# Stage A's running maxima: copied to all partitions by DMA within SBUF instead of by products with a table

## The diff under test

The rows go from `gate` to all 128 partitions by four transfers within SBUF, each of one row of 256 numbers, issued from POOL's queue once the maxima are ready. They land in `hid` and `sil`, which are not otherwise in use there. `a_dist` reads them from there and no longer waits for the scores; `a_prob` now does. The third product of `a_scores` is gone, and so is the table: 512 columns of the array of constants, in SBUF and in the load that fills it. Semaphore `decay_loaded` becomes `a_tables_loaded`, counted up by the decay table and then by the four rows.

```diff
-for _name, _n in (("ident", P), ("ones", P), ("sel", AH * P), ("zT", S), ("nrmw", 4), ("inv", BROT // 2), ("maskA", S),
+for _name, _n in (("ident", P), ("ones", P), ("zT", S), ("nrmw", 4), ("inv", BROT // 2), ("maskA", S),
...
-    sel = np.zeros((AH, AH, P))
-    for h in range(AH):
-        sel[h, h] = 1.0
-    put("sel", sel)
...
-        sel = C("sel").rearrange("p (h m) -> p h m", h=AH)
+
+        top = [(hid, sil)[h // 2][:, h % 2, :] for h in range(AH)]
...
             pool.wait_ge(raw_loaded[4], loaded(RING + 4))
-            nc.gpsimd.dma_start(A_dec, D["decay"]).then_inc(sem("decay_loaded"), 16)
+            nc.gpsimd.dma_start(A_dec, D["decay"]).then_inc(sem("a_tables_loaded"), 16)
             nc.gpsimd.dma_start(posi[:, :], D["positions"][0].rearrange("(t p) -> p t", p=P), allow_slow_non_contiguous=True)\
                 .then_inc(sem("pos_loaded"), 16)
+
+            pool.wait_ge(sem("a_tables_loaded"), 16)
+            pool.wait_ge(sem("g_m"), 1)
+            for h in range(AH):
+                nc.gpsimd.dma_start(top[h], gate[h:h + 1, 6, :].unsqueeze(1).to_broadcast([1, P, S])).then_inc(sem("a_tables_loaded"), 16)
...
-            dve.wait_ge(sem("decay_loaded"), 16)
+            dve.wait_ge(sem("a_tables_loaded"), 16)
...
             def a_dist(h):
 
-                dve.wait_ge(sem("a_scores"), h + 1)
+                dve.wait_ge(sem("a_tables_loaded"), 16 + 16 * AH)
                 dve.wait_ge(sem("am_ready"), 1)
                 if h >= 2:
                     dve.wait_ge(sem("a_p_ready"), h - 1)
-                mb = ps[4 + h % 2]
+                mb = top[h]
...
             def a_prob(h):
 
+                dve.wait_ge(sem("a_scores"), h + 1)
                 dve.wait_ge(sem("a_e_ready"), h + 1)
...
                 mm(ps[6 + h % 2][:, 0:S], A_kT[:, h, 0:P], A_qT[:, h, :], start=True, stop=True)
-                mm(ps[6 + h % 2][:, S:384], A_kT[:, h, P:S], A_qT[:, h, P:S], start=True, stop=True)
-                mm(ps[4 + h % 2][:, 0:S], sel[0:4, h, :], gate[:, 6, :], start=True, stop=True)\
+                mm(ps[6 + h % 2][:, S:384], A_kT[:, h, P:S], A_qT[:, h, P:S], start=True, stop=True)\
                     .then_inc(sem("a_scores"), 1)
```

## The computation

```python
def mlstm_mixer(u, w_in, b_gates, g_out, w_out):
    ...
    q, k, v, o, gl = jnp.split(u @ w_in, [sq, 2 * sq, 2 * sq + sv, 2 * sq + 2 * sv], axis=-1)
    gl = gl.astype(F32) + b_gates.astype(F32)
    log_i = gl[..., :h]
    log_f = jax.nn.log_sigmoid(gl[..., h:])
    ...
    def step(carry, xs):
        c_st, n_st, m_st = carry
        qc, kc, vc, ic, fc = xs
        bcum = jnp.cumsum(fc, axis=-1)
        btot = bcum[..., -1]
        dmat = jnp.where(causal, bcum[..., :, None] - bcum[..., None, :] + ic[..., None, :], -jnp.inf)
        inter = bcum + m_st[..., None]
        m_t = jnp.maximum(inter, jnp.max(dmat, axis=-1))
        w_intra = jnp.exp(dmat - m_t[..., None])
        w_inter = jnp.exp(inter - m_t)
        qk = jnp.einsum('bhtd,bhsd->bhts', qc, kc) * w_intra
        num = jnp.einsum('bhts,bhsv->bhtv', qk, vc) + w_inter[..., None] * jnp.einsum('bhvd,bhtd->bhtv', c_st, qc)
        ...
```

## Baseline

| what | value |
| --- | --- |
| time, median of 3 runs | 1043.7 us (1043.46 to 1043.88) |
| the profiled execution, its own time | 1045.74 us |
| its span, first to last instruction | 1043.9 us |
| mean granted TensorE clock | 0.998 |
| busy: TensorE products, VectorE, ScalarE, POOL | 1035.0 us (99%), 843.2 us (81%), 593.9 us (57%), 21.6 us (2%) |
| from HBM | 181.03 MB, 174 GB/s over the span |

### Its profile

The page is one execution under the profiler, slowest core; times in us unless marked ns, Lnnn a source line. Parts: engine busy times, 40 slices in busy tenths (PEclk is TensorE's granted clock), DMA queues, the critical chain, the costliest instruction groups (busy, mean ns, idle before and its releaser), DMA issues.

```text
span 1043.9 us, 13327 instructions
## 1 busy us (share of the span) xinstructions
PE 1035.0 (99%) x4884; PEld 842.5 (81%) x4884; DVE 843.2 (81%) x1366; ACT 593.9 (57%) x897; POOL 21.6 (2%) x30
## 2 busy tenths in 40 slices
PE   9999999999999999999999999999999999999998
PEld 7777778888888888788888888887777888888887
DVE  5887889688777987896987788989978878878784
ACT  5845464565645656654656564538656446465562
POOL 3021000000000000000000000000000000000000
PEclk9999999999999999999999999999999999999999
DMA  8863378373365543683742654444443467739243
GB/s 242 256 194 101 120 229 286 125 257 112 117 206 182 181 142 126 217 281 119 248 160 80 224 171 130 146 159 147 157 161 127 150 190 258 245 122 301 85 152 108
DMA packets 135706, 182.97 MB, mean 175 GB/s; under 512 B 12588, under 2 KB 82730, under 8 KB 135514
## 3 DMA queue, kind: packets, MB, share of 16 engines
q1 hardware_dynamic: 134130, 178.36, 53.0%
q0 software_dynamic: 1104, 3.21, 1.5%
q10 hardware_dynamic: 408, 0.56, 0.2%
HBM read 181.03 MB, written 1.05 MB: 174 GB/s over the span
## 4 chain that ended last, share of the span: by engine, by line
PE 90%; DVE 5%; ACT 2%; SPq 1%; DMA 1%; issue 1%; DVEq 0%
PE ps L2162 13%; PE ps L2167 13%; PE ps L2163 13%; PE ps L2179 7%; PE ps L2180 7%; PE ps L2184 7%; PE ps L2302 4%; PE ps L2304 4%; PE ps L2307 4%; PE ps L2145 3%; PE ps L2147 3%; PE ps L2146 3%; DVE wlo L1169 1%; PE ps L2252 1%; PE ps L2235 1%; DMA raw<-in_a_w_in 1%
## 5 line engine op out<-in xcount | busy, mean ns | idle before, releaser
L1169 DVE TENSOR_TENSOR wlo<-raw,whi 128x1024 fp32r<-128x1024 f32 (+1 forms) x290 | 349.3, 1230 | 35.8 <-ACT whi L625 34.4
L625 ACT ACTIVATE whi<-raw 128x1024 fp32r<-128x1024 f32 (+1 forms) x290 | 295.6, 1053 | 116.1 <-DMA raw<-in_ffn_w_in 33.7
L2162 PE MATMUL ps<-whi,ath 128*128 128x512 f32 (+1 forms) x688 | 274.5, 400 | 2.3 <-ACT whi L625 0.7
L2163 PE MATMUL ps<-whi,atl 128*128 128x512 f32 (+1 forms) x688 | 266.4, 388 | 0.0
L2167 PE MATMUL ps<-wlo,ath 128*128 128x512 f32 (+1 forms) x688 | 182.9, 388 | 0.0
L2162 PEld LDWEIGHTS ps<-whi,ath 128*128 128x128 f32 x688 | 129.3, 188 | 35.7 <-issue 6.0
L2167 PEld LDWEIGHTS ps<-wlo,ath 128*128 128x128 f32 x688 | 128.2, 188 | 27.3 <-DVE wlo L1169 0.6
L2163 PEld LDWEIGHTS ps<-whi,atl 128*128 128x128 f32 x688 | 129.4, 188 | 24.7 <-issue 0.5
L2179 PE MATMUL ps<-whi,brh 128*128 128x512 f32 x272 | 106.6, 392 | 0.0
L2180 PE MATMUL ps<-whi,brl 128*128 128x512 f32 x272 | 105.9, 389 | 0.0
L1183 DVE TENSOR_TENSOR wlo<-work,whi 128x1024 fp32r<-128x1024 f32 x84 | 98.7, 1219 | 4.4 <-ACT whi L642 4.4
(11 more groups left out here) (380 smaller groups left out, 1418.4 us busy)
## 6 DMA issues: line engine op xcount, KB each, us to landing
raw<-in_ffn_w_in SPq DMA_DIRECT2D x112, 256.0 KB, 3.6
raw<-in_w_in SPq DMA_DIRECT2D x104, 256.0 KB, 2.9
raw<-in_ffn_w SPq DMA_DIRECT2D x100, 256.0 KB, 3.7
raw<-in_ffn_w_out SPq DMA_DIRECT2D x88, 256.0 KB, 3.5
work<-in_ffn_w_in SPq DMA_DIRECT2D x64, 256.0 KB, 4.8
raw<-in_a_w_in SPq DMA_DIRECT2D x48, 256.0 KB, 5.2
raw<-in_b_w_in SPq DMA_DIRECT2D x48, 256.0 KB, 3.1
work<-in_ffn_w SPq DMA_DIRECT2D x32, 256.0 KB, 4.9
```

Source lines behind the costliest of these rows:

```text
L625: a_(unit_view(whi, slot, w), unit_view(raw, slot, w), ACT.Copy).then_inc(hi_ready, 1)
L1169: v_.tensor_tensor(unit_view(wlo, slot, w), unit_view(raw, slot, w), unit_view(whi, slot, w), ALU.subtract).then_inc(lo_ready, 1)
L2162: mm(ps[bk + apart * t][:, 0:w], ath[:, k, t * P:(t + 1) * P], rh[:, kk, :], start=k == 0, stop=False)
L2163: mm(ps[bk + apart * t][:, 0:w], atl[:, k, t * P:(t + 1) * P], rh[:, kk, :], start=False, stop=False)
```

## Expected

TensorE was taken to bound stage A. Savings of 2.9 us (products), 0.7 us (smaller load) and 0.5 us (clock) summed to 4.1 us, giving 1039.6 us, range 1037.8 to 1041.4.

## On the chip

The edit cost 0.8% of the run time.

The changed kernel takes 1052.45 us, median of 4 runs (1052.03 to 1053.64), against 1043.79 us (1043.46 to 1046.5). The ratio is 1.008, with a 95% interval of 1.0065 to 1.0094: it is slower.

A forecast was written before the change was run, and what follows sets the result against it.

The forecast's parts named there:

- four small transfers in a row should land by 56 us: Four added 128 KB transfers, issued at 46.5 us and used at 79.4 us, were to land by 56 us.
- a late arrival: Slower case: transfers taking 9.2 us each in turn end at 83.8 us, giving 1046.9 us; chance of slower 0.04.
- The four products with the table: Stage A, TensorE's chain: four products at 0.62 us (2.5 us) and two slower followers (0.4) go, saving 2.9 us.
- The start: Near 27 us: 256 KB less load lands a weight unit 0.7 us earlier; shorter idle spares 0.5 us of lowered clock.

## Afterwards

### Why the prediction was wrong

Forecast were 1039.6 us (1037.8 to 1041.4), faster by over 0.2% with a chance of 0.86 and slower with 0.04; measured were 1052.45 us, beside 1043.79 us before. Step by step:

- **The step that failed: "four small transfers in a row should land by 56 us" and disturb nothing.** They were sized by their bytes and by a 512 KB load that had taken 9.2 us. That load reads HBM. The new ones read 128 KB each out of a single partition of SBUF, because the row of a head, 1 KB, lies on one partition and is read from there 128 times. So they took about 5 us each, at 26 GB/s, and the last landed near 67 us. With the same transfers reading 128 partitions of SBUF, the first two landed in 2.4 and 2.6 us and the kernel took 1040.33 us; reading rows of HBM, it took 1040.41 us, 12.0 us less than the changed kernel.
- **The price was looked for in the wrong place.** The forecast asked when the rows would arrive against when they are read (79.4 us before), and named a late arrival as the way to a slower kernel. It did see that the transfers read single partitions, and reckoned 9.2 us for each and 1046.9 us if so (from 46.5 us, four times 9.2 us end at 83.3, not at 83.8 us). But the rows land near 67 us, well ahead of their use. What they hurt is the weights: for some 20 us they hold the 16 DMA engines nearly all of the time (94.5% from 50 to 60 us), and the weight loads on another queue fall from 1.58 MB to 0.05 MB in those 10 us. One load of weights takes 20.8 us instead of 3.2. TensorE uses up what is in the ring of weights and stops for 4.8 us, and once more for 2.2 us when POOL's delayed sums are due.
- **The clock nearly doubles that.** Behind the two stops the granted clock is 0.50, the 1.2 GHz level, for 4 and for 6 us, with partly lowered stretches around them; by an estimate from the rows this costs about 6.0 us. Stops and clock, 7.0 + 6.0 = 13.0 us, stand against 12.7 us of loss between the trace of the changed kernel and the one with rows from HBM, both counted from the first weight block behind the gates of stage A to the first product of its output projection (33.02 to 116.75 us, and 33.42 to 104.42 us). That second trace has 0.6 us of stops of its own in the stretch; less these, 12.4 us are explained.
- **The four products with the table were worth 2.9 us, as forecast.** Each pair of heads takes 1.32 and 1.31 us on the chain instead of 2.75 and 2.75: 2.87 us in all.
- **The start was sized from one execution.** The forecast gave the smaller load of constants 0.7 + 0.5 us, by an idle stretch near 27 us in the profile of before. That profile's own execution took 1045.74 us, 2.0 above the median; of 17 later executions of that kernel ten took 1043.0 to 1043.8 us and seven 1044.85 to 1046.36. In the trace of the changed kernel TensorE came 2.6 us earlier out of the start, but the medians do not bear that out: the kernel with rows from HBM gained 3.3 us in all, of which 2.9 are the products. With the table loaded again it took 1041.18 us instead of 1040.41 us, a difference inside the intervals, and the kernel before with only the transfers added loads the table and was not idle near 27 us. The means point the same way: 1044.20 us before, 1041.34 us with the products gone and the table still loaded, 1040.62 us without the table. So the load may be worth about 0.7 us, by fewer slow executions and not by a faster best one; it stays open.

The main cause of the measured time is the reading of 512 KB from single partitions of SBUF, which takes some 20 us and keeps the weights out of the DMA engines for that long: with the rows read from HBM the kernel took 1040.41 us, not 1052.45. The four transfers alone, added to the kernel before, made it 1055.94 us beside 1044.54 us, one run of each. Other causes were tried and fell. From ScalarE's queue the same transfers still took 18.6 us and the kernel 1050.43 us, so it is not POOL's queue; they went as 512 packets of 1 KB there and as 128 of 4 KB on POOL's, so it is not a fixed cost of a packet. With each row cut into two transfers the kernel took 1052.61 us, so it is not a fixed cost of each piece. A copy within SBUF from all partitions was quick, so it is not the copy within SBUF.

The ports of SBUF bear on why one partition gives no more than this. The Trainium skill, "SBUF — State Buffer", section "Door 1: The DMA port swizzle", states that DMA reaches SBUF through 16 ports by partition number and that partitions 0 to 3 share one, measured there at 27.6 GB/s. The trace agrees: the rows lie on partitions 0 to 3, and 26 GB/s were moved for them. By that figure of the Trainium skill 512 KB would need 524,288 / 27.6e3 = 19 us, an estimate; the runs show about 20.
No run here tells a limit of the port from one of the partition, since none read several partitions of one port. Nor does one tell the partition from the bytes: none read different bytes of one partition, and only from HBM was one row read 128 times without harm.
That the weights on another queue starved is shown by the rows. The Trainium skill, "DMA: Bandwidth & Descriptors", section "Queues, rings and completion order", states that each DMA engine takes turns between the queues that have work, a whole packet at a time. The trace agrees in part: a packet of the rows kept its engine for 2.29 us and one of the weights for 0.08 us (medians), and q0 had 94.5% of the engines' time against 1.3% for q1. But turns one for one would give as many packets of each, and from 50 to 60 us it shows 98 of q0 (66 of them with the rows) and 26 of q1; why the weights got fewer stays open.

### What to carry to other kernels

A transfer that spreads one partition's row over all partitions is priced by its source: divide the total bytes written by the rate that single partitions gave (26 GB/s here), not by the rate of the DMA engines. While it ran, the weights on the other queue got 5 GB/s instead of 158, so a kernel that streams weights has to have that many microseconds of work in its buffers; here a product of 0.62 us per row, out of TensorE's time, was much cheaper. And when a profile's own execution is slower than the median, a stall in it is not yet a stall of the kernel.

### What the runs showed of the hardware that was not expected

- The busy share of the DMA engines doesn't tell what they move: 0.96 at 32 GB/s beside 0.61 at 187 GB/s in the same 10 us of the kernel before.
- The same kind of transfer came as 128 packets of 4096 bytes on POOL's queue and as 512 of 1024 bytes on ScalarE's. A packet of 4096 bytes took 2.29 us from one partition of SBUF, 0.18 us from 128 and 0.16 us from HBM (medians).
- ScalarE's queue blocked where POOL's did not: the third and fourth issue of a row took 2.5 and 5.5 us of the queue, against 0.54 us each on POOL's. Beside it 61 to 65 GB/s were moved in all from 54 to 62 us, against 32 GB/s in the changed kernel from 50 to 60 us, and the one run took 1050.43 us against 1052.45.
- Idle of TensorE and the clock behind it don't go together simply: 1.5 us idle near 27 us were followed by 0.60 and 0.50 in the kernel before, and 2.2 us in about the same place by 1.00 in the run with the table loaded again.
